# Four ranked experts share each block of 128 rows, as column tiles of 32, instead of one expert per block

### What is the reference?

```python
D_MODEL, N_EXPERTS, EXPERT_FF, TOP_K = 1024, 64, 256, 8      # 512 latent and 128 context tokens
...
    scores = jax.nn.sigmoid((t @ p['w_router']).astype(jnp.float32))
    sel = scores + p['b_router'].astype(jnp.float32)
    ...
    _, idx = lax.top_k(jnp.where(emask, sel, -jnp.inf), TOP_K)      # emask: the best 4 of 8 groups
    w = jnp.take_along_axis(scores, idx, axis=-1)
    w = w / jnp.sum(w, axis=-1, keepdims=True) * ROUTED_SCALE
    routed = routed_experts(t, idx, w.astype(t.dtype), p['we_gate'], p['we_up'], p['we_down'])
...
    def block(args):                   # of routed_experts: up to 128 tokens of one expert
        tok, g, e = args
        xb = t_pad[tok]
        hb = jax.nn.silu(xb @ wg[e]) * (xb @ wu[e])
        return (hb @ wd[e]) * g[:, None]
```

### What does the change do?

Experts are ranked by their count, and four neighbours in rank (a quad) are held in the four slots together. A quad gets n strips of 32 rows an expert, n by the largest count of the four: 2, 3, 4 or 6 (6 again in a further round for counts over 192), and so n blocks of 128 rows for its four experts. A block whose strips belong to different experts is multiplied as column tiles of 64 or 32, each with its own expert's weights. TensorE has one loop for each class of quads, with slots known when it is built; a round ends with the down product of its last block. The routing has the ranking and the class arithmetic, the list is read by four gathers, y is stored by block, and the spare rows of y in DRAM are written once during the scan.

```diff
--- before.py
+++ after.py
...
+                spare_rows = m.y_dram[MIN_BLOCKS * P:, :].rearrange("(r p) d -> p r d", p=P)
+                for r in range(0, MAX_BLOCKS - MIN_BLOCKS, 8):
+                    sp.dma_start(spare_rows[:, r:r + 8, :], m.const[:, 0:D].unsqueeze(1).to_broadcast([P, 8, D])
+                                 ).then_inc(rows_defined, 16)
...
-MAX_BLOCKS = N_EXP + T * TOP_K // P
-
-
-
-
-TAB = 5
-(B_EXPERT, B_PART, B_ROW, B_SLOT, U_BLOCK) = range(5)
+STRIP, PARTS = 32, T // 32
+QUADS = N_EXP // 4
+MIN_BLOCKS, MAX_BLOCKS, MAX_ROUNDS = T * TOP_K // P, 112, 28
+ROOM = 6 * STRIP
+
+
+TAB = 8
+(V_EXPERT, V_DONE) = (0, 4)
+
+
+COUNTS = (N_SIX, N_FOUR, N_THREE, N_TWO, LAP_FOUR, LAP_THREE, LAP_TWO, R_FOUR, R_THREE, R_TWO, N_LAPS, N_ROUNDS, LAST_LAP) = range(13)
...
                 pool.wait_ge(list_rows, 1)
-                pool.indirect_dma_start(m.list_u, None, m.list_dram.rearrange("(r p) c -> r (p c)", p=P),
-                                        bass.IndirectOffsetOnAxis(ap=m.list_row[:], axis=0)).then_inc(list_in, 16)
+                for g in range(4):
+                    pool.indirect_dma_start(m.list_u[:, g * STRIP:(g + 1) * STRIP], None,
+                                            m.list_dram.rearrange("(r p) c -> r (p c)", p=STRIP),
+                                            bass.IndirectOffsetOnAxis(ap=m.list_row[:, g:g + 1], axis=0)).then_inc(list_in, 16)
...
+                pe.wait_ge(move_ok, 1)
+                pe.matmul(ps_r[:, 0:2 * N_EXP], ones, flat(moved), start=True, stop=True).then_inc(move_mm, 1)
                 down(0)
+                pe.wait_ge(row_ok, 1)
+                pe.matmul(ps_r[:, 256:256 + N_EXP], ones, tmp[:], start=True, stop=True).then_inc(row_mm, 1)
...
                 dve.wait_ge(cnt_mm, 1)
                 ch.link(dve.tensor_copy(cnt[:], ps_r[:, 0:N_EXP]))
...
+                ch.link(dve.scalar_tensor_tensor(out=key[:], in0=cnt[:], scalar=float(N_EXP), in1=given(C_REV, N_EXP),
                                                  op0=ALU.mult, op1=ALU.add))
-                take(c(U_BLOCK), base[:], iota_p)
-
-                ch.link(dve.tensor_tensor_scan(end[:], ones[:, 0:N_EXP], cnt[:], 0.0, ALU.mult, ALU.add))
-                ch.link(dve.tensor_sub(base[:], end[:], cnt[:]))
-                take(c(B_ROW), base[:], c(B_EXPERT))
-                ch.link(dve.tensor_add(c(B_ROW), c(B_ROW), offset[:]))
-                dve.tensor_copy(tab[:], col[:]).then_inc(tab_ok, 1)
-                ch.link(dve.scalar_tensor_tensor(out=last[:], in0=c(B_EXPERT), scalar=float(NT), in1=c(B_PART),
+                ch.link(dve.tensor_mul(tmp[:], cnt[:], ident[:, 0:N_EXP]))
+                ch.link(dve.tensor_reduce(cnt_p[:], tmp[:], AX.X, ALU.add))
+                ch.link(dve.scalar_tensor_tensor(out=key_p[:], in0=cnt_p[:], scalar=float(N_EXP), in1=given(C_REV_P, 1),
                                                  op0=ALU.mult, op1=ALU.add))
-                dve.tensor_copy(m.list_row[:], last[:]).then_inc(list_rows, 1)
+                ch.link(dve.tensor_scalar(hit[:], key[:], key_p[:], None, ALU.is_gt))
+                ch.link(dve.tensor_reduce(rank_p[:], hit[:], AX.X, ALU.add))
+                ch.link(dve.tensor_scalar(hit[:], iota_e, rank_p[:], None, ALU.is_equal))
+                ch.link(dve.tensor_scalar(moved[:, 0, :], hit[:], cnt_p[:], None, ALU.mult))
+                dve.tensor_scalar(moved[:, 1, :], hit[:], iota_p, None, ALU.mult).then_inc(move_ok, 1)
+                dve.wait_ge(move_mm, 1)
+                ch.link(dve.tensor_copy(flat(by_rank), ps_r[:, 0:2 * N_EXP]))
...
+                ch.link(dve.tensor_tensor(over[:], eight(most, 8), per_row(given(C_BOUND, 8), 8), ALU.is_gt))
+                ch.link(dve.tensor_reduce(bound[:], over[:, 0:4, :], AX.X, ALU.add))
+                ch.link(dve.tensor_reduce(rounds[:], over[:, 4:8, :].rearrange("p r g -> p g r"), AX.X, ALU.add))
...
+                ch.link(dve.tensor_tensor(kind4[:], eight(number, 4), per_row(bound[:], 4), ALU.is_lt))
+                ch.link(dve.tensor_mul(kind4[:], kind4[:], per_row(given(C_WEIGHT, 4), 4)))
+                ch.link(dve.tensor_reduce(kind[:], kind4[:].rearrange("p r g -> p g r"), AX.X, ALU.add))
+                ch.link(dve.tensor_mul(blocks[:], kind[:], rounds[:]))
+                ch.link(dve.tensor_tensor_scan(ends[:, 0, :], ones[:, 0:QUADS], blocks[:], 0.0, ALU.mult, ALU.add))
...
+                dve.tensor_copy(m.list_row[:], list_row4[:]).then_inc(list_rows, 1)
...
-                dve.wait_ge(list_in, 16)
+                dve.wait_ge(list_in, 64)
...
-                def arrived(s, laps):
-                    sp.wait_ge(gu_in[s], 32 * laps)
-                    sp.sem_inc(gu_ready, 1)
-                    sp.wait_ge(dn_in[s], 32 * laps)
-                    sp.sem_inc(dn_ready, 1)
-
+                def next_gu(v, s):
+                    e, used = expert(v, s), done(v - 1, s)
+                    sp.wait_ge(gu_mm, used)
+                    load_gu(e, s)
+
+                def next_dn(v, s):
+                    e, used = expert(v, s), done(v - 1, s)
+                    sp.wait_ge(y_mm, 2 * used)
+                    load_dn(e, s)
+
+                for b in range(2):
+                    sp.sem_inc(hsT_ok[b], 1)
+                for c in range(2):
+                    sp.sem_inc(y_half_ok[c][1], 1)
+                n, last = count(sp, N_ROUNDS, 5, MAX_ROUNDS), count(sp, N_ROUNDS, 5, MAX_ROUNDS)
+                first = [expert(0, s) for s in range(SLOTS)]
                 for s in range(SLOTS):
                     if s == SHARED:
                         sp.wait_ge(s_gu_mm, 2)
-                    load_gu(s, s)
-                    if s == SHARED:
-                        sp.wait_ge(s_y_mm, 3)
-                    load_dn(s, s)
+                    load_gu(first[s], s)
                     if s:
-                        arrived(s - 1, 1)
-                with sp.Fori(1, N_EXP // SLOTS) as i:
-                    for s in range(SLOTS):
-                        used = entry(sp, SLOTS * i + s - (SLOTS - 1), U_BLOCK, 1, MAX_BLOCKS)
-                        sp.wait_ge(gu_mm, used)
-                        load_gu(s, SLOTS * i + s)
-                        sp.wait_ge(y_mm, 2 * used)
-                        load_dn(s, SLOTS * i + s)
-                        if s:
-                            arrived(s - 1, i + 1)
-                        else:
-                            arrived(SLOTS - 1, i)
-                arrived(SLOTS - 1, N_EXP // SLOTS)
+                        load_dn(first[s - 1], s - 1)
+                next_gu(1, 0)
+                sp.wait_ge(s_y_mm, 3)
+                load_dn(first[SHARED], SHARED)
+                for s in range(1, SLOTS):
+                    next_gu(1, s)
+                    next_dn(1, s - 1)
+                with sp.Fori(2, n) as v:
+                    next_gu(v, 0)
+                    next_dn(v - 1, SLOTS - 1)
+                    for s in range(1, SLOTS):
+                        next_gu(v, s)
+                        next_dn(v, s - 1)
+                next_dn(last - 1, SLOTS - 1)
...
                 def store(b, i, made):
-                    at = entry(pool, 2 * made + b - 2, B_ROW, 0, T * TOP_K + T - P)
-
-                    if b:
-                        pool.wait_ge(y_store[0], 16 * made)
-                    else:
-                        pool.wait_ge(y_store[1], 16 * i)
                     for c in range(2):
-                        pool.wait_ge(y_half_ok[c][b], made)
-                    pool.dma_start(m.y_dram[bass.ds(at, P), :], y[:, b, :]).then_inc(y_store[b], 16)
+                        pool.wait_ge(y_half_ok[c][b], made + b)
+                    pool.dma_start(y_blocks[bass.ds(2 * i + b, 1)].rearrange("a p d -> p (a d)"), y[:, b, :]
+                                   ).then_inc(y_store[b], 16)
...
+                def tiles(slots):
+                    at = [0] + [g for g in range(1, Q) if slots[g] != slots[g - 1]]
+                    at = at if at in ([0], [0, 2]) else list(range(Q))
+                    return [(slots[g], g * STRIP, (at + [Q])[n + 1] * STRIP) for n, g in enumerate(at)]
+
+                def turn_hs(b, lap):
+                    pe.wait_ge(hs_ok[b], lap)
                     for k in range(2):
                         mm = pe.transpose(ps_gu[:, b, k * P:(k + 1) * P], hs[:, b, k * P:(k + 1) * P], ident)
                     mm.then_inc(hs_turned[b], 1)
 
-                def down(b, i, slot, expert):
-                    pe.wait_ge(hsT_ok[b], i + 1)
-                    pe.wait_ge(dn_ready, expert + 1)
+                def down(b, lap, slots, arrivals):
+                    pe.wait_ge(hsT_ok[b], lap + 1)
+                    for s in sorted(set(slots)):
+                        pe.wait_ge(dn_in[s], arrivals)
                     for c in range(2):
-                        pe.wait_ge(y_half_ok[c][1 - b], i + b)
+                        pe.wait_ge(y_half_ok[c][1 - b], lap)
```

(174 more changed lines are left out.)

88 lines of the change are left out of this document (63 added, 25 removed).

### What did one profiled run look like?

How to read it: one execution, slowest core, us unless ns; L and a number is a source line. 1 busy time by engine, 2 the same in 40 slices (tenths; PEclk the granted TensorE clock), 3 DMA queues, 4 the chain that set the end, 5 groups by cost and what they waited for, 6 DMA issues and landing times. The chain is left out here.

```text
span 1905.7 us, 27222 instructions
## 1 busy us (share of the span) xinstructions
PE 1791.8 (94%) x9540; PEld 970.2 (51%) x9541; DVE 669.7 (35%) x1057; ACT 325.2 (17%) x599; POOL 555.7 (29%) x703
## 2 busy tenths in 40 slices
PE   6998998999989999999988899999999999999956
PEld 4544555998556655554454344444444444444422
DVE  4014602354787442000278122222222222222237
ACT  1002301322543110000120111111111111111101
POOL 0000002232122111111035444444444444444444
PEclk9998998999999999999988999999999999999988
DMA  9731103000111111512300999999899998899367
GB/s 378 295 133 38 56 22 148 4 7 4 43 42 42 42 43 56 204 64 72 121 23 13 361 369 396 394 403 400 313 340 404 399 393 341 326 392 405 131 254 297
DMA packets 109008, 389.17 MB, mean 204 GB/s; under 512 B 16487, under 2 KB 17095, under 8 KB 108410
## 3 DMA queue, kind: packets, MB, share of 16 engines
q1 hardware_dynamic: 77902, 292.29, 40.3%
q0 software_dynamic: 31024, 95.70, 13.1%
HBM read 342.95 MB, written 44.98 MB: 204 GB/s over the span
## 5 line engine op out<-in xcount | busy, mean ns | idle before, releaser
L2193 PE MATMUL ps_gu_b<-slots,proj 128*128 x1120 | 505.0, 594 | 0.0
L2193 PEld LDWEIGHTS ps_gu_b<-slots,proj 128*128 128x128 f32 x1120 | 204.8, 190 | 239.2 <-issue 239.2
L2092 POOL DMA_INDIRECT proj<-h_dram,idx_b x288 | 277.6, 964 | 77.1 <-issue 66.8
L1257 PE MATMUL ps_merge<-hT_back,merge_ring 128*128 128x512 f32 (+1 forms) x1024 | 285.5, 435 | 7.5 <-ACT merge_gate L1348 4.5
L2177 PE MATMUL ps_y_b<-slots,proj 128*128 x560 | 251.9, 592 | 1.1 <-ACT proj L2227 1.1
L1257 PEld LDWEIGHTS ps_merge<-hT_back,merge_ring 128*128 128x128 f32 x1024 | 159.4, 191 | 132.6 <-issue 128.4
L2281 DVE TENSOR_TENSOR proj<-proj,ps_gu_b 128x256 f32<-128x256 f32 x70 | 29.5, 422 | 515.8 <-ACT proj L2218 515.8
L2177 PEld LDWEIGHTS ps_y_b<-slots,proj 128*128 128x128 f32 x560 | 106.4, 190 | 134.7 <-issue 134.7
L2105 POOL DMA_DIRECT2D y_dram<-proj x70 | 41.2, 588 | 323.6 <-ACT proj L2223 323.6
L617 PE MATMUL ps_in<-hT,w_tiles 128*128 128x128 f32 (+1 forms) x384 | 110.5, 449 | 6.2 <-PEq L110 6.2
L1225 POOL TENSOR_TENSOR merged<-merged,merge_part 128x640 f32<-128x640 f32 x23 | 38.0, 1650 | 226.6 <-DVE merge_part L1421 226.6
(11 more groups left out here) (390 smaller groups left out, 1990.3 us busy)
## 6 DMA issues: line engine op xcount, KB each, us to landing
slots<-we_gate SPq DMA_DIRECT2D x64, 1024.0 KB, 10.3
slots<-we_up SPq DMA_DIRECT2D x64, 1024.0 KB, 12.1
slots<-we_down SPq DMA_DIRECT2D x128, 512.0 KB, 5.5
y_dram<-proj POOLq DMA_DIRECT2D x70, 512.0 KB, 6.9
wmod<-w_mod SPq DMA_DIRECT2D x6, 4096.0 KB, 21.3
merge_ring<-w_merge SPq DMA_DIRECT2D x32, 640.0 KB, 3.8
w_tiles<-w_mix SPq DMA_DIRECT2D x22, 512.0 KB, 3.4
proj<-h_dram,idx_b POOLq DMA_INDIRECT x288, 6.2
```

Of the source, the lines that this page charges most:

```text
L1257: mm = pe.matmul(logit(b)[:, lo:hi], w[:, f % 2, k * P:(k + 1) * P], hT[:, k, lo:hi], start=(k == 0), stop=(k == KD - 1))
L2092: pool.indirect_dma_start(xg[:, b, g * D // Q:(g + 1) * D // Q], None, quarters, bass.IndirectOffsetOnAxis(ap=idx[:, b, g:g + 1], axis=0)) ...
L2193: mm = pe.matmul(ps_gu[:, b, :].rearrange("p (c n) -> p c n", c=2), xT[:, b, k, :], w_gu[:, bass.ds(slot, 1), k // 4, :, k % 4, :].rearran ...
```

### How fast was the old version?

| what | before |
|---|---|
| three timed runs, median (lowest to highest) | 1911.83 us (1906.39 to 1913.05) |
| span of the profiled execution | 1905.7 us |
| busy share of the span: PE, DVE, ACT, POOL | 94%, 35%, 17%, 29% |
| gate and up weights loaded | 64 + 64 transfers of 1024 KB |
| down weights loaded | 128 transfers of 512 KB |
| stores of y (one for a block) | 70 of 512 KB |
| HBM traffic, whole span | 342.95 MB read, 44.98 MB written, 204 GB/s |

### Did it help?

The edit cost 0.71% of the run time.

| | before | after |
|---|---|---|
| timed runs, median (lowest to highest) | 1911.83 us (1906.03 to 1913.05, 5 runs) | 1923.38 us (1916.71 to 1928.40, 5 runs) |
| ratio, with 95% interval | | 1.0071 (1.0043 to 1.0098): 0.7% slower, which at a margin of 2% counts as the same |
| span of the profiled execution | 1905.7 us | 1925.1 us (that execution took 1927.0 us) |
| routed blocks | 70 | 52 |

The profiled execution of after is one of its slower runs and that of before one of its faster, so the two traces differ by 19.4 us where the medians differ by 11.6.

What follows compares the result with a forecast made beforehand. The prediction took TensorE as the expert stage's bound, only just, with DMA close behind. Larger bounds per round gave 680 us, 690 with prefetch, a gain of 60; less 12 to 15 for routing, net about 47: 1864 us, range 1825 to 1905.

Steps and rivals of the forecast that it cites:

- The spare-row writes should hide in the scan: In the scan: the writes to spare rows of y were expected to add no time.
- Routing, forecast as 12 to 15 us more: In the routing: over 60 more small VectorE operations at 0.15 to 0.3 us give back 12 to 15 us.
- The estimate of 50 to 56 blocks: In the expert stage: grouping experts into quads cuts the routed blocks from 70 to 50 to 56.
- the two bounds: In the expert stage: six-block rounds bound by TensorE (68 us against 47), two-block rounds by DMA (36 against 22).
- the forecast was 690, a gain of 60: Expert stage: 680 us summed over rounds plus 10 us for imperfect prefetch, a gain of 60.
- 137, 188, 175 and 180 us: Expert stage: times for rounds of six, four, three and two blocks, each by its larger bound, together 680 us.
- the feared way to 1990 us: Expert stage: 64-column tiles run one after the other, two-tile blocks cost 21.6 us; chance of slower overall 0.10.
- priced at 13 to 16 us: Expert stage: cost of a four-tile block, from 165 ns per 32-column instruction against 594 ns for a full one.
- the assumed 2.5 us: Expert stage: time at each round's end where nothing overlaps the last block's swish, some 2.5 us.

### Why was the prediction wrong?

It forecast 1864 us, faster; the kernel took 1923.38 us against 1911.83 before and was 0.7% slower. The main cause is one side effect of the change: 37.7 MB written to spare rows of y in DRAM during the scan, only so that every row the last gather may read is defined. Taken out alone, the kernel took 1884.22 us, 1.3% faster than the kernel before (1907.65 us on that chip). On the medians that is 39 us; on the two ratios to before, 1.0071 and 0.9868, it is 2.0%, 39 us; by the start of the merge (the stage behind the scan) in the traces, 509.3 against 472.4 us, 37 us.

**"The spare-row writes should hide in the scan": the step that failed.** The scan left the DMA engines nearly idle (a share of 0.02), and the prediction took a transfer on idle engines that nobody waits for as free. Nobody waited for the data: the writes ended near 425 us, and the scan ran on until 508. But the scan's code is unrolled, nearly 60 TensorE instructions a us (6,691 in 113 us before), and the instructions come by DMA too, in packets of 16 KB on a queue of their own (69 of them, 1.13 MB, in the whole kernel). With the writes under way TensorE stood still about 2 us in every 6.9, each time after some 255 instructions: 13 waits, 24.4 us. Each wait ended 1.2 to 1.6 us after a packet of instructions had landed, and the packets came late: fourteen in a row took 95.6 us where the fourteen from the same start took 59.1 us before. That is 36.6 us, all that the scan lost.

The granted clock fell too, but as a consequence more than as a second cause. It was 1.00 in the scan before from 330 us on; after, it was 1.00 over the first waits and then averaged 0.83 to 0.91 from 360 to 440 us, a mix of the two levels of 2.4 and 1.2 GHz. TensorE was busy for 11.0 us more for the same instructions, and idle for 25.5 us more. But the waits were shorter where the clock was lower: 0.8 to 1.0 us behind the three stretches with a clock of 0.61 to 0.79, 1.7 to 3.0 us behind the nine with 0.93 or more. From wait to wait the former took 7.0 to 7.5 us and the latter 6.3 to 7.3, so the packets set the pace in both, and the clock cost little on top.

What was run bears this out. Moved to the merge, where TensorE runs longer matmuls, eight instructions a us, the same writes cost no more than a few us (1886.61 us, 2.4 over the kernel without them, within the spread of the runs). And in the expert stage of before, whose code is a loop, TensorE was busy for 80.00 of 80 us under a DMA share of 1.02. So a full DMA by itself does not slow TensorE. What holds a packet back behind the writes, the queues of the DMA engines or the memory, no run separates.

The Trainium skill (Runtime: NRT & Kernel Launch, Instruction fetch mechanics) says that instructions come in blocks of 256, fetched over a DMA queue of the sequencer's own, and that the cost of crossing into the next block is mostly hidden. This case's trace agrees on the block (some 127 matmuls with as many weight loads between two waits) and on the queue (one packet of 16 KB for each), and disagrees on hidden: beside the writes a crossing showed as a wait of about 2 us, while before, with 23 packets in the same 108 us, one wait of 1.5 us showed.

**Routing, forecast as 12 to 15 us more: a term too small.** It took 23.5 us more in the traces. The longer VectorE chain itself was sized well: 16.8 us from the counts to the list of rows against 9.4, and about 6 us of tables behind it, 13.4 us in all. Not seen was an order on another engine: TensorE waited for VectorE's input to the row sums (a small product that gives every partition the experts' first rows) before it made the shared expert's third product, and VectorE, whose next work was that product's, then sat idle for 9.4 us until it was through. With that product put ahead of the row sums, in a kernel without the spare-row writes, VectorE's part of the routing took 33.6 us instead of 43.3, though the whole kernel gained only 4.9 us (1879.31 against 1884.22 us), since the routed part ran 6.5 us longer in that run.

**The start of the expert stage, not in the sum: 6.4 us.** The shared expert's first product took 9.24 us against 7.03 before, and TensorE idled 3.65 us ahead of the first routed block; that idle time stands where it reads its ten loop counts, but no run took them away.

**Blocks and the expert stage: right in the mechanism, and in the total partly by luck.** The estimate of 50 to 56 blocks held (52), and so did the two bounds: TensorE full in rounds of six, the DMA full in rounds of two (TensorE busy 48 of 80 us at 374 GB/s). The routed part took 686.3 us against 739.2; the forecast was 690, a gain of 60, and the gain was 53. But the terms of that sum missed both ways. Rounds of six, four, three and two were put at 137, 188, 175 and 180 us (the last for five rounds); by the start of each class in the trace they took 132, 173, 148 and 233 us. The rounds of two were six, at 39 us each and not 36, and what the others took less cancelled that.

Tiles of 64 columns do run side by side (228 ns an instruction by busy time at full clock, against 448 for a full one), so the feared way to 1990 us did not occur. Blocks of four tiles were priced at 13 to 16 us from 165 ns an instruction of 32 columns, read beside 594 ns for a full one. The 594 ns are the length of an instruction that overlaps its neighbours, and by busy time over count the same row gives 451; in the changed kernel an instruction of 32 columns took 113 ns, which makes about 11 us a block. The end of a round cost less than the assumed 2.5 us: TensorE waited there 13 times, 9.5 us in all, at most 0.8 us each.

### What carries over to other kernels?

A transfer that nobody waits for is not free while an engine runs long unrolled code of short instructions, since the instructions come by the same DMA engines: ask who else uses these in that stretch, and put such writes where the instruction rate is low, or do without them. An engine that waits for "issue" at even steps of some 255 instructions beside a full DMA is worth a look at the instruction queue's packets. When a new wait is put into the order of one engine, look at what stands behind it in that order and who waits for that. When two bounds lie close together, as TensorE and DMA did here, sum the larger of the two by class of work, and check the classes and not only the total: here the total came within 1% while the classes were off by 4 to 29% in both directions.

### What did the runs show of the hardware?

- With 4 MB writes queued on all DMA engines (share 1.02, 405 to 418 GB/s), some 255 instructions of TensorE took 6.3 to 7.5 us, and the packets of 16 KB that bring them started 6.8 us apart; without the writes the same code ran at 128 matmuls in 4.3 us (3,345 in 113 us), with packets 4.2 us apart.
- Column tiles with different weights run side by side in float32: at a granted clock of 1.00, 113 ns (128x32) and 228 ns (128x64) an instruction by busy time, against 448 ns for 128x128, so a split block cost at most 2% more than a full one. At 0.80 the 128x64 ones took 259 ns.
- In the stretch bound by DMA the rate differed between executions of nearly the same program, 371 to 383 GB/s, which is 6 us over the last 200 us; why stays open.
